# Keys of half the cache rows turned in 32x32 blocks by VectorE instead of by the tensor engine

**Profile.** The page is one execution under the profiler, slowest core; times in us unless marked ns, Lnnn a source line. Parts: engine busy times, 40 slices in busy tenths (PEclk is TensorE's granted clock), DMA queues, the critical chain, the costliest instruction groups (busy, mean ns, idle before and its releaser), DMA issues.

```text
span 925.6 us, 19660 instructions
## 1 busy us (share of the span) xinstructions
PE 859.5 (93%) x7464; PEld 751.7 (81%) x7464; DVE 501.3 (54%) x961; ACT 304.6 (33%) x499; POOL 113.9 (12%) x197
## 2 busy tenths in 40 slices
PE   4889999999999999999999848998899999999996
PEld 3789999998997999966656524665777999999996
DVE  1445454543355667566656566657446565544363
ACT  1333333332323336453434511000225334432331
POOL 2000000000021000132223223230130000000021
PEclk9999999999999999999999988999999999999999
DMA  9999979785755252378778698898391555434401
GB/s 323 370 307 357 308 255 312 253 320 185 300 199 182 92 182 59 125 243 268 230 232 289 205 369 289 296 333 311 87 338 57 167 182 176 145 137 156 159 1 51
DMA packets 122163, 204.83 MB, mean 221 GB/s; under 512 B 7548, under 2 KB 56982, under 8 KB 121970
## 3 DMA queue, kind: packets, MB, share of 16 engines
q1 hardware_dynamic: 104976, 163.08, 50.9%
q0 software_dynamic: 11648, 38.45, 12.4%
q10 hardware_dynamic: 5474, 2.39, 1.0%
HBM read 199.01 MB, written 4.88 MB: 220 GB/s over the span
## 4 chain that ended last, share of the span: by engine, by line
PE 83%; DVE 5%; DMA 4%; issue 2%; ACTq 2%; ACT 2%; POOL 1%; POOLq 1%; DVEq 0%; SPq 0%
PE bank L741 19%; PE bank L743 18%; PE bank L742 18%; PE bank L704 8%; PE bank L1015 3%; PE bank L1251 3%; PE bank L723 3%; PE bank L1055 2%; DMA kv<-in_cache_v 2%; ACTq L1515 2%; DMA wring<-in_w_ada 1%; DMA region<-in_x_sample 1%; DVE wring_rounded L1590 1%; PE bank L1200 1%; PE bank L1187 1%
## 5 line engine op out<-in xcount | busy, mean ns | idle before, releaser
L741 PE MATMUL bank<-hn_rounded,kv_rounded 128*128 128x288 f32 x928 | 276.7, 298 | 5.9 <-DVE wring_rounded L1590 4.1
L742 PE MATMUL bank<-xs_rounded,kv_rounded 128*128 128x288 f32 x928 | 274.4, 296 | 0.0
L743 PE MATMUL bank<-hn_rounded,wring_rounded 128*128 128x288 f32 x928 | 273.6, 295 | 0.0
L1590 DVE TENSOR_TENSOR wring_rounded<-wring,kv_rounded 128x1024 fp32r<-128x1024 f32 (+1 forms) x164 | 188.3, 1198 | 71.7 <-ACT kv_rounded L1311 71.6
L1311 ACT CAST kv_rounded<-wring 128x1024 fp32r<-128x1024 f32 (+1 forms) x164 | 158.5, 1026 | 162.0 <-PE bank L743 109.7
L741 PEld LDWEIGHTS bank<-hn_rounded,kv_rounded 128*128 128x128 f32 x928 | 174.4, 188 | 10.2 <-DVE wring_rounded L1590 4.7
L743 PEld LDWEIGHTS bank<-hn_rounded,wring_rounded 128*128 128x128 f32 x928 | 175.4, 189 | 0.0
L742 PEld LDWEIGHTS bank<-xs_rounded,kv_rounded 128*128 128x128 f32 x928 | 174.9, 189 | 0.0
L741 PE MATMUL bank<-region_rounded,kv_rounded 128*128 128x288 f32 x352 | 105.5, 300 | 1.6 <-DVE modT L1582 1.6
L742 PE MATMUL bank<-region_rounded,kv_rounded 128*128 128x288 f32 x352 | 104.6, 297 | 0.0
L743 PE MATMUL bank<-region_rounded,wring_rounded 128*128 128x288 f32 x352 | 104.2, 296 | 0.0
(11 more groups left out here) (275 smaller groups left out, 987.4 us busy)
## 6 DMA issues: line engine op xcount, KB each, us to landing
wring<-in_ffn_up SPq DMA_DIRECT2D x44, 1024.0 KB, 7.7
wring<-in_w_ada SPq DMA_DIRECT2D x36, 1024.0 KB, 10.9
wring<-in_ffn_down SPq DMA_DIRECT2D x16, 1024.0 KB, 7.3
kv<-in_cache_v SPq DMA_DIRECT2D x64, 256.0 KB, 4.9
kv<-in_cache_v POOLq DMA_DIRECT2D x64, 256.0 KB, 5.2
wring<-in_w_in SPq DMA_DIRECT2D x14, 1024.0 KB, 6.4
kv<-in_cache_k SPq DMA_DIRECT2D x44, 256.0 KB, 4.5
kv<-in_cache_k POOLq DMA_DIRECT2D x44, 256.0 KB, 4.8
```

The costliest lines, as they stand in the source:

```text
L741: nc.tensor.matmul(out, hi, rhs_hi, start=start, stop=False)
L742: nc.tensor.matmul(out, hi, rhs_lo, start=False, stop=False)
L743: return nc.tensor.matmul(out, lo, rhs_hi, start=False, stop=stop)
L1590: v.tensor_tensor(wringR[:, slot, c, :], wring[:, slot, c, :], whiR[:, u % 2, c, :], ALU.subtract).then_inc(s_wlo, 1)
```

**Starting point.**

| | before |
|---|---|
| time, median of 3 runs | 927.63 us (926.8 to 931.42) |
| profiled execution | 927.22 us, span 925.6 us |
| PE / VectorE / ScalarE / GpSimd busy | 93% / 54% / 33% / 12% |
| granted TensorE clock, mean | 0.983 |
| HBM over the span | 220 GB/s |

**Task.**

```python
def moba_sample(q, k, v, cache_k, cache_v, page_table):
    ...
    l_own = own_block_logits(q, k_own, t, own_start + jnp.arange(k_own.shape[1]), slopes)
    n_sel = min(MOBA_TOPK, j)
    ...
    k_full = cache_k[page_table[:, : j * ppb]].reshape(b, j, MOBA_BLOCK, h, hd)
    kmean = jnp.mean(k_full.astype(jnp.float32), axis=2)
    gate = jnp.einsum("bqhd,bnhd->bqhn", q.astype(jnp.float32), kmean)
    _, idx = lax.top_k(gate, n_sel)
    ...
    l_sel = selected_logits(q, k_sel, t, idx, slopes)
    return attend_merged(l_sel, v_sel, l_own, v_own)
```

**Modification.** Units of rows 0 to 3 and of rows 4 to 7 now alternate. Keys of rows 4 to 7 are turned in place by VectorE, which turns each 32x32 block of a page pair where it lies. What results has 32 features on 32 partitions for each of the four key groups of a page, so the queries are spread into zero-padded weights `W` (16 small products, one ScalarE copy, eight GpSimd products), and 16 products of 64 columns in each quarter unit give the logits straight from the page buffer. These logits lie in another order: own constants, selection, exponentials per row (four for a block instead of one), and turning back by products with a 0/1 matrix `pick`. ScalarE alone copies the turned keys of rows 0 to 3, over three banks instead of four. The loads of the DeltaNet state move from ScalarE's queue to SyncE's, between value pages.

```diff
+UNITS = [(0, 0), (0, 1), (1, 0), (0, 2), (1, 1), (0, 3), (1, 2), (0, 4), (1, 3), (0, 5), (1, 4), (0, 6), (1, 5), (0, 7), (1, 6), (1, 7)]
+ATTEND = {0: 0, 1: 1, 2: 2, 3: 3, 4: 4, 6: 5, 7: 6, 8: 7, 9: 8, 10: 9}
...
+            for i in (1, 2):
+                for k in range(4):
+                    if i == 2 and half == 0:
+                        if k == 0:
+                            eng.wait_ge(s_qkn, 1)
+                            eng.wait_ge(s_lev, NBLK + 1)
+                            eng.wait_ge(s_own, 1)
+                        eng.dma_start(st[k], a["state_gdn"][0, :, k].rearrange("b k v -> k b v")).then_inc(s_st, 16)
+                    eng.wait_ge(s_PV, i * 4 + (k - 3))
+                    v_step(eng, half, k, i * 16 + 8 * (k // 2))
...
+            for x in range(4):
+                for kb in range(4):
+                    m = mm(ps[6][32 * kb:32 * kb + 32, 0:256].rearrange("p (i c j n) -> p i c j n", i=2, c=4, j=2)[:, x // 2, :, x % 2, :],
+                           ident[:, 32 * x:32 * x + 32], mqT[:, :, SEQ + 16:TOK], start=True, stop=True, tile_position=(0, 32 * kb))
+            m.then_inc(s_q4, 1)
...
+            def turned_logits(i, x):
+
+                u = UNITS[i][1]
+                pe.wait_ge(s_X, 4 * u + x + 1)
+                if x == 0:
+                    pe.wait_ge(s_ld, u) if u else pe.wait_ge(s_W, 2)
+                keys = k_unit(i, x).rearrange("p y (f l) -> p y f l", f=16)
+                for j in range(4):
+                    for c in range(4):
+                        ins = mm(ps[3][32 * c:32 * c + 32, 64 * x:64 * x + 64], W[x][:, j // 2, 2 * c + j % 2, :], keys[:, :, 4 * c + j, :],
+                                 start=(j == 0), stop=(j == 3), tile_position=(0, 32 * c))
+                ins.then_inc(s_kt, 2)
...
                     for y in range(2):
-                        m = T(ps[5][:, y * P:(y + 1) * P], pex[:, n % 2, y * P:(y + 1) * P], P)
+                        if n < NBLK:
+                            m = T(ps[5][:, y * P:(y + 1) * P], pex[:, n % 2, y * P:(y + 1) * P], P)
+                            continue
+                        for b4 in range(4):
+                            for kb in range(4):
+                                at = y * P + 32 * b4
+                                m = mm(ps[5][32 * kb:32 * kb + 32, at:at + 32], SD[:, b4, n - NBLK, 32 * y:32 * y + 32],
+                                       pick[:, 32 * kb:32 * kb + 32], start=True, stop=True, tile_position=(0, 32 * kb))
...
-            for m in range(4 * 2 * NBLK):
-                n, c = m // 4, m % 4
-                for pair in range(2):
-                    pe.wait_ge((s_ktA, s_ktD)[pair], m + 1)
...
+            w = 0
+            for i, (g, blk) in enumerate(UNITS):
+                for c in range(4):
+                    if g:
+                        if c == 0 and UNITS[i - 1][0] == 0:
+                            logits(w - 1)
+                        turned_logits(i, c)
+                    else:
+                        for pair in range(2):
+                            p = 2 * w + pair
+                            if p >= 3:
+                                pe.wait_ge(s_ktA, p - 2)
...
+            for i, (g, blk) in enumerate(UNITS):
+                for c in range(4 if g == 0 else 0):
+                    act.wait_ge(s_qk, w + 1)
+                    for pair in range(2):
+                        act.wait_ge(s_kt, 8 * i + 2 * c + pair + 1)
+                        nc.scalar.copy(ktb[:, c % 2, pair, :], ps[(2 * w + pair) % 3][:, :]).then_inc(s_ktA, 1)
+                    w += 1
...
-            act.wait_ge(s_qkn, 1)
-            act.wait_ge(s_lev, 2 * NBLK + 1)
-            act.wait_ge(s_own, 1)
-            for hh in range(HG):
-                act.dma_start(st[hh], a["state_gdn"][0, :, hh].rearrange("b k v -> k b v")).then_inc(s_st, 16)
...
+            def turned(i):
+
+                for x in range(4):
+                    for y in range(2):
+                        dve.wait_ge(s_kv[y][4 * (i % 3) + x], 16 * (i // 3 + 1))
+                    keys = k_unit(i, x).rearrange("p y n -> p (y n)")
+                    v.transpose(keys, keys).then_inc(s_X, 1)
+                    yield
+
+            def turned_block_logits(u):
+
+                dve.wait_ge(s_kt, 8 * UNITS.index((1, u)) + 8)
...
+                v.tensor_reduce(gtsD[:, :, u], b, AX_X, ALU.add)
+                v.tensor_tensor(SD[:, :, u, :], b, biasQ[:, 64 * u:64 * u + 64].unsqueeze(1).to_broadcast([P, 4, 64]), ALU.add).then_inc(s_ld, 1)
...
+            for i, (g, blk) in enumerate(UNITS):
+                ahead = turned(i + 1) if i + 1 < 2 * NBLK and UNITS[i + 1][0] else iter(())
+                if i:
+                    pg, pblk = UNITS[i - 1]
+                    turned_block_logits(pblk) if pg else block_logits(pblk)
+                next(ahead, None)
+                if i == 14:
+                    selection(0)
+                if i in ATTEND:
+                    normalise(ATTEND[i])
...
```

More of the change, by code:

```diff
@@ L62, in const_layout @@
     names = [("ident", P), ("ones", P), ("tri", P), ("later", P), ("triS", P), ("laterS", P),
-             ("lev", 7 * P), ("mh8", P), ("lower8", 64), ("biasS", PAST), ("biasO", 64),
-             ("dist", 3 * P), ("hmask", 512), ("selbt", 16), ("bdm", NB)]
+             ("lev", 7 * P), ("mh8", P), ("lower8", 64), ("biasS", PAST), ("biasO", 32),
+             ("dist", 3 * P), ("hmask", 512), ("selbt", 16), ("bdm", NB),
+             ("one32", 32), ("pim", 4), ("pick", P), ("biasR", P), ("biasQ", 512), ("same", P)]
     at, out = 0, {}
@@ L98, in make_consts @@
     put("biasS", slope[:, None] * (np.arange(PAST)[None, :] - PAST - t[:, None]))
[L99 to L104, removed]
+    j = np.arange(32)
+    ok = (j[None, :] // NT == i[:, None] // 32) & (j[None, :] % NT <= t[:, None])
+    put("biasO", np.where(ok, slope[:, None] * (j[None, :] % NT - t[:, None]), NEG))
+    hr, kb = 2 * (i // 32) + (i % 8) // 4, (i % 32) // 8
+    slr = 2.0 ** -(hr + 1.0)
+    col = np.arange(512)
+    put("biasQ", slr[:, None] * ((col // 32) * PAGE + 32 * kb[:, None] + col % 32 - PAST - t[:, None]))
+    row = np.zeros((P, 4, 32))
+    for b in range(4):
+        ok = (kb == 0)[:, None] & (j[None, :] // NT == 4 + b) & (j[None, :] % NT <= t[:, None])
+        row[:, b, :] = np.where(ok, slr[:, None] * (j[None, :] % NT - t[:, None]), NEG)
+    put("biasR", row.reshape(P, -1))
+    put("same", (hr[:, None] == hr) & (t[:, None] == t))
+    put("pick", (kb[:, None] == i // 32) & (hr[:, None] == (i % 32) // NT) & (t[:, None] == t))
+    put("one32", (hr[:, None] == j // NT) & (t[:, None] == j % NT))
+    put("pim", i[:, None] // 32 == np.arange(4))
     d0 = np.where(i[None, :] <= i[:, None], i[None, :] - i[:, None], NEG)
@@ L281, in build_program @@
         negm = at_(2)
-        sown = at_(2, 32)
-        pown = at_(2, 32)
-        rsum = at_(2, NBLK + 1)
+        sown = at_(1, 32)
+        pown = at_(1, 32)
+        rsum = at_(1, NBLK + 1)
         rin = at_(8)
         ownT = at_(2, P)
+        SD = shaped(region[:, PAST:2 * PAST], 4, NBLK, 64)
+        pick, biasR = cT[:, 0:4, :].rearrange("p a b -> p (a b)"), cT[:, 4:8, :].rearrange("p a b -> p (a b)")
+        late = wflat[:, 11524:12164]
+        biasQ, same = late[:, 0:512], late[:, 512:640]
+        W = [shaped(wflat[:, x:x + 512], 2, 8, 32) for x in (7268, 7780, 8292, 11012)]
+        Q4 = sgf[:, 256:512].rearrange("p (i f b t) -> p i f b t", i=2, f=8, b=4)
+        sownD, pownD, rsumD = at_(4, 32), at_(4, 32), at_(4, 9)
+        nbD, mb, mbT, ownmD = at_(4, 8), at_(32), at_(32), at_(4)
+        dsm = carver(xsf[:, HG * TOK:2 * HG * TOK])
+        Gs, cmpC, cmpD = dsm(4, 8), dsm(4, 8, 8), dsm(4, 8, 8)
+        cntD, penD, bmxD, gtsD = dsm(4, 8), dsm(4, 8), dsm(4, 8), dsm(4, 8)
+        mt, mtT, nm8 = dsm(32), dsm(32), dsm(8)
         ident, ones, tri, later = cst("ident"), cst("ones"), cst("tri"), cst("later")
@@ L391, in build_program @@
         s_qbd = sem("s_qbd_ready")
-        s_kv = [[sem(f"s_kv{i}_page{y}_landed") for i in range(KU)] for y in range(2)]
-        s_vq = [[sem(f"s_vquad{i}_half{y}_landed") for i in range(4)] for y in range(2)]
+        s_kv = [[sem(f"s_page_slot{i}_half{y}_landed") for i in range(KU)] for y in range(2)]
+        s_vq = [s_kv[y][4:8] for y in range(2)]
+        KUSES = len(range(1, 2 * NBLK, 3))
         s_wo = [sem(f"s_wout{i}_landed") for i in range(2)]
@@ L399, in build_program @@
         s_ktA = sem("s_kt_copied_act")
-        s_ktD = sem("s_kt_copied_dve")
+        s_q4 = sem("s_query_spread_psum")
+        s_q4e = sem("s_query_spread_copied")
+        s_W = sem("s_query_weights")
+        s_X = sem("s_key_pages_turned")
+        s_ld = sem("s_turned_logits_copied")
+        s_bmd = sem("s_turned_block_max")
+        s_G = sem("s_gates_and_sums_psum")
         s_qk = sem("s_logits_psum")
@@ L543, in v_step @@
             for x in (2 * half, 2 * half + 1):
```

(183 more changed lines are left out.)

86 lines of the change are left out of this document (48 added, 38 removed).

**Predicted.** The prediction took the tensor engine to lead the key loop: 19 us less there, 5 us less from the state-load wait, about 5 us given back, in sum 19 us less, so 908 us, range 888 to 925 us.

**Effect.** Faster: a run takes 3.1% less time than it did.

The changed kernel took 901.6 us (median of 4 runs, 898.59 to 905.62) against 928.94 us before (median of 4 runs, 926.8 to 931.42); the ratio is 0.9691, 95% interval 0.9651 to 0.9732, so it is 3.1% faster. The profiled execution is the longest of the four (905.62 us), so its span of 904.0 us lies only 21.6 us under that of before. Of the changed kernel's four runs the two shorter ones (898.59 and 898.95 us) had a mean granted clock of 0.98, the two longer ones of 0.97.

A forecast was written before the change was run, and what follows sets the result against it.

The forecast's parts named there:

- the give-back: Choosing rows by matmul, sixteen query copies instead of eight and extra setup: about 5 us lost again.
- Relief of the tensor engine: Key loop: turned quarter units cost the tensor engine about 0.64 us instead of 1.6, 31 us less over eight units.
- Price of VectorE's turn: Key loop: 32 turns of 128x1024 at 1.2 us each replace 64 copies of 0.69 us on VectorE.
- A loop of 108 us: Loop over sixteen key units: near 108 us, 19 us less, as not all of the 31 us arrives.
- the page stream: Key loop: 30.4 MB at 334 GB/s takes 91 us of the 127, with the prefetch in effect shallower.
- State loads: Behind the key loop: the tensor engine's 11.8 us wait for ScalarE goes away, counted as 5 us.
- The slower outcome: VectorE's turn over 2 us a page, state loads delaying values by 10 us: about 940 us; chance of slower 0.10.

The follow-up runs named there:

- the wide filler: Changed kernel with two long products of 256 columns, results unused, ahead of each turned quarter unit; 928.92 us, ratio 0.9992.

**Why the prediction was right, and where it was not.**

**The main cause.** The kernel went from 928.94 to 901.6 us because the tensor engine has some 30 us less to do in the loop over the key pages, where it led: its busy time there fell from 123.7 to 91.9 us and the loop, counted from its first turn, from 128.7 to 102.9 us. When long, useless products were put onto the tensor engine, so that its busy time in the loop rose to 125.0 us, and nothing else of the changed kernel was altered, the loop took 130.4 us and the kernel 928.92 us, a ratio of 0.9992 to the kernel before. The forecast was 908 us; the two terms that it missed, the loop and the give-back below, both made it too cautious.

**Relief of the tensor engine, forecast 31 us: right.** A quarter unit whose keys VectorE turns was priced at 0.64 us of the tensor engine instead of 1.6, from moved columns; it measured 0.65 us, and the busy time fell by 31.8 us.

**Price of VectorE's turn, forecast 1.2 us: right, with some luck.** A turn of 128x1024 measured 1.23 us, so 32 turns (39 us) took the place of 64 copies (44 us) and VectorE's load in the loop fell a little, from 82.7 to 78.7 us. The estimate was said to come from the copy of 128x512, 0.69 us; by size that copy gives 1.38 us. The Trainium skill ("Vector Engine (DVE) Microarchitecture Reference", The reshape front-end and per-opcode configuration) says that the 32x32 turn is pipelined to one element per cycle and lane; the trace agrees in that the turn costs about what a plain operation on two tiles of this size does, 1.22 us in the feed-forward. With the turns cut to one block in 32 the kernel took 897.42 us, some 5.7 us less, so they were nearly all hidden.

**A loop of 108 us, 19 us shorter: it took 102.9 us, 25.8 us shorter, and the reason given for the loss was wrong.** The step that failed: that the page stream, at 334 GB/s and with a shallower prefetch because a page is turned a unit early, would keep 12 of the 31 us. In the middle of the loop the pages came at 344 GB/s with DMA busy 96%, and VectorE waited for key pages 3.0 us in all, while the tensor engine was busy 68.6 of 70 us: both were near their limits, and the tensor engine was still the one that led. What kept some 6 us of the gain was, as far as the traces show, a new wait at the loop's end that the forecast did not have: 6.9 us in which the tensor engine waited for a bank that VectorE emptied late, behind a selection and three turns, followed by work at half clock (granted clock 0.50 from 499.7 to 510 us). With only that order changed the tensor engine's waits there fell to 4.4 us and the kernel took 897.03 us, some 4.6 us less by the ratios (0.9641 against 0.9691), with intervals that overlap.

**State loads, 5 us of an 11.8 us wait: right in size, as far as the spread allows, and in reason.** Moved alone on the kernel before they brought 6.4 us (924.38 us, ratio 0.9931, interval 0.9892 to 0.9971); put back into the changed kernel they cost 3.8 us by the ratios (907.65 us, ratio 0.9732), which is within the spread of the runs. In that last run a wait of 11.0 us returned and the waits for value pages fell from 7.5 to 2.2 us: the pages pace this stage, and they catch up by about half of another wait of the tensor engine.

**Give-back of 5 us, for choosing by products, more query copies and extra setup: too much, some 2 us are seen.** The setup cost nothing that the traces show: from the start of the last long stream of products ahead of the loop (299.0 us before, 301.5 us after) to the first turn of a key page it took 101.8 us before and 101.4 us after. The loop of the changed kernel did start 2.1 us later in its profiled run, and its first 16 turns took 3.62 us instead of 1.97, at a granted clock of 0.53. But the shift stands already where the feed-forward's products start, at 44.4 us instead of 42.2. In five kernels that differ from the changed one only in later steps these products start between 42.0 and 44.2 us, and the 16 turns took 2.04 us each time. So neither is a cost of the change. Choosing by products cost little: the stage behind the loop took 133.4 us with it in two runs whose loop ended without the long gap, against 131.8 us in the old form with the state loads moved.

**The slower outcome, 940 us,** needed turns of over 2 us a page and state loads that hold up the value pages. A turn of two pages took 1.23 us, and SyncE spent 0.4 to 1.4 us on each state load, where ScalarE's queue had spent 3.4 us on the last one and 11.5 us on the three before it.

**What to carry to other kernels.**

Work that one engine leads with can move to an engine that idles at the same moment, even when busy time does not fall there: ask what the leading engine loses, whether the receiver's total stays under the new pace, and put the load back in a few long instructions to see that this was the cause. When the receiver also empties the banks that the leading engine waits for, its program order becomes part of the path, so look at the last unit, where nothing else hides it. A wait in a stage that a page stream paces is worth only part of its length.

**What the runs showed that was not expected.**

Many short products seem to have run ahead of the supply of instructions. With 48 products of 64 columns in a row, three times the usual 16, the tensor engine waited 30.3 us in the loop for nothing that the profile shows, in 14 pieces of up to 4.5 us; with about the same order of extra time in 64 long products it did so in pieces of at most 0.4 us. The queues of these runs over the loop, first the threefold products, then the wide filler (kind: packets, MB, share):

```profile
q8 instruction: 28, 0.46, 1.1%
```

```profile
q8 instruction: 14, 0.23, 0.7%
```

Twice as much instruction code was loaded, in transfers of 16 KB, and each of the 14 waits ended 2.2 to 2.7 us after such a transfer had started. The Trainium skill ("Runtime: NRT & Kernel Launch", Instruction fetch mechanics) says that code is streamed in blocks of 16 KiB and that this is mostly hidden; here 28 packets make 0.46 MB, which agrees with the size, and the waits do not look hidden. That they are waits for code rests on this coincidence; no run tested it by itself. With them the threefold products cost some 61 us of loop time instead of 37.
